# Last experts of a four-block network: slabs of 512 columns through one ring of split blocks, and the first overflow tile as a ninth run

### Which function is being tuned?

```python
def _swiglu(x, w_gate, w_up, w_down):
    return (jax.nn.silu(x @ w_gate) * (x @ w_up)) @ w_down

def _moe_swiglu(x, router_w, w_gate, w_up, w_down):       # D_FF = 2816, N_EXPERTS_2 = 8, TOP_K = 2
    t = x.reshape(B * S, D)                                # 256 x 1024
    logits = (t @ router_w).astype(jnp.float32)
    top_vals, top_idx = lax.top_k(logits, TOP_K)
    w = jax.nn.softmax(top_vals, axis=-1)
    combine = jnp.einsum('nk,nke->ne', w, jax.nn.one_hot(top_idx, N_EXPERTS_2, dtype=jnp.float32))
    out = jnp.zeros_like(t)
    for e in range(N_EXPERTS_2):
        out = out + combine[:, e:e + 1].astype(t.dtype) * _swiglu(t, w_gate[e], w_up[e], w_down[e])
    return out.reshape(B, S, D)
...
x = _layer_norm(DEEPNORM_ALPHA * x + f, ln_gain[layer, 1], ln_bias[layer, 1])
```

### What does the change do?

The last stage gets functions of its own. A run of an expert has six slabs: five of 512 hidden columns and one of 256. Gate, up and down blocks (128 x 1024 each) take turns in one ring of six split buffers, in the order gate, up, down of the slab before. All engines' programs are unrolled, over nine runs: the eight experts, and then the first overflow tile, whose expert number SyncE reads from the router's result (if there is no overflow tile the ninth run still goes over an empty selection). More overflow tiles than one still take the old path. The scatter is accumulated over all runs in PSUM banks 4 to 7, and x is scaled and added once at the end. The overflow list is made inside the first slab on VectorE. The core of the diff:

```diff
+class Wide:
+    caps, maxx, experts, runs, units, slabs, lg_bank, done = (P,), 3, 8, 9, 11, 6, 4, 1
...
+    def wide_plan(ph):
+        p = Names()
+        steps = steps_of(ph)
+        p.sequence = []
+        for i, (e, n) in enumerate(steps):
+            p.sequence += slab_blocks(ph, e, n, 0) + slab_blocks(ph, e, n, 1)
+            if i:
+                p.sequence += slab_blocks(ph, *steps[i - 1], 2)
+        p.sequence += slab_blocks(ph, *steps[-1], 2)
+        p.position = {b: k for k, b in enumerate(p.sequence)}
...
+    def wide_buffer(ph, block):
+        return plan[ph.tag].position[block] % 6
+    def wide_buffer_user(ph, block):
+        p = plan[ph.tag]
+        k = p.position[block] - 6
+        return p.sequence[k] if k >= 0 else None
...
+    def load_wide(sp, ph):
+        p = plan[ph.tag]
+        def gate_up(w, e, n):
+            for part in range(2 if full(ph, n) else 1):
+                q, fill = p.gu_slot[e, n, part]
+                old = p.gu_at.get((q, fill - 1))
+                for half in range(2):
+                    k = slice(4 * half, 4 * half + 4)
+                    if old:
+                        sp.wait_ge(*wide_low(ph, *old, 2 * half + 1))
+                    elif half == 0 and p.prev_gu[q] is not None:
+                        wait(sp, *p.prev_gu[q])
+                    if full(ph, n):
+                        sp.dma_start(B.gu[q][:, k, :], w[part][:, k, 512 * n:512 * n + 512]).then_inc(s.gu_in[q], 16)
+                if not full(ph, n):
+                    for m in range(2):
+                        sp.dma_start(B.gu[q][:, :, FC * m:FC * m + FC],
+                                     w[m][:, :, 512 * n:512 * n + FC]).then_inc(s.gu_in[q], 16)
...
+        for e in range(ph.runs):
+            if e < ph.experts:
+                which = e
+            else:
+                sp.wait_ge(sem("routed"), ph.r + 1)
+                which = sp.value_load(B.xi[0:1, 0:1], min_val=0, max_val=ph.experts - 1)
+            w = [m[ph.layer, which] for m in (ph.wg, ph.wu, ph.wd)]
+            for n in range(ph.slabs):
+                gate_up(w, e, n)
+                if before_:
+                    down(*before_)
+                before_ = (w, e, n)
+        down(*before_)
...
+    def pe_wide_gate_or_up(pe, ph, e, n, part):
+        for block in slab_blocks(ph, e, n, part):
+            b, kg = wide_buffer(ph, block), block[3]
+            pe.wait_ge(*wide_low(ph, *block))
+            for k in (2 * kg, 2 * kg + 1):
+                for m, (pa, pw) in enumerate(PASSES):
+                    mm = pe.matmul(PS[:, part, :], (B.xehi, B.xelo)[pa][e % 2][:, k, :],
+                                   (B.whi, B.wlo)[pw][:, b, (k % 2) * 512:(k % 2 + 1) * 512],
+                                   start=(k == 0 and m == 0), stop=(k == KD - 1 and m == 2), skip_group_check=True)
+            mm.then_inc(s.gu_used, 1)
+    def pe_wide_turn(pe, ph, e, n):
+        pe.wait_ge(s.h_done, units_done(ph, e, n))
+        chunks = 4 if full(ph, n) else 2
+        for c in range(chunks):
+            mm = pe.transpose(PS[:, 1, c * P:(c + 1) * P], h_wide[:, c * P:(c + 1) * P], ident)
+        mm.then_inc(s.t_done, chunks // 2)
+    def pe_wide_down(pe, ph, e, n):
+        if n == 0:
+            wait(pe, s.y_lo, ph.j0 + e)
+        pe.wait_ge(s.ht_lo, units_done(ph, e, n))
+        for block in slab_blocks(ph, e, n, 2):
+            b, k = wide_buffer(ph, block), block[3]
+            pe.wait_ge(*wide_low(ph, *block))
+            for c in range(2):
+                for m, (pa, pw) in enumerate(PASSES):
+                    mm = pe.matmul(PS[:, 2 + c, :], (hThi_wide, hTlo_wide)[pa][:, k, :],
+                                   (B.whi, B.wlo)[pw][:, b, c * 512:(c + 1) * 512],
+                                   start=(n == 0 and k == 0 and m == 0), stop=False, skip_group_check=True)
+            mm.then_inc(s.dn_used, 1)
...
+    def pe_wide_scatter(pe, ph, e):
+        pe.wait_ge(s.pickT_out, ph.j0 + e + 1)
+        pe.wait_ge(s.y_lo, ph.j0 + e + 1)
+        for t in range(NT):
+            for c in range(2):
+                for m, half in enumerate((B.yhi, B.ylo)):
+                    mm = pe.matmul(PS[:, 4 + 2 * t + c, :], B.PT[e % 2][:, t, :], half[:, c * 512:(c + 1) * 512],
+                                   start=(e == 0 and m == 0), stop=False, skip_group_check=True)
+        mm.then_inc(s.scattered, 2)
+    def pe_wide_phase(pe, ph):
+        pe_router(pe, ph)
+        pe.wait_ge(sem("x_lo"), NT * (ph.r + 1))
+        for half in range(2):
+            pe_wide_gather(pe, ph, 0, half, half)
+        pe_wide_pickT(pe, ph, 0, 2)
+        steps = steps_of(ph)
+        for i, (e, n) in enumerate(steps):
+            if i:
+                pe_wide_turn(pe, ph, *steps[i - 1])
+            if n == 0:
+                pe.wait_ge(s.xe_lo, ph.j0 + 2 * e + 2)
+                pe.wait_ge(s.pickT_out, ph.j0 + e + 1)
+            elif n in (2, 3) and e + 1 < ph.runs:
+                pe.wait_ge(s.xe_lo, ph.j0 + 2 * e + n + 1)
+            elif n == 4 and e + 1 < ph.runs:
+                pe.wait_ge(s.pickT_out, ph.j0 + e + 2)
+            pe_wide_gate_or_up(pe, ph, e, n, 0)
+            if n == 2 and e:
+                pe_wide_scatter(pe, ph, e - 1)
+            if i:
+                pe.wait_ge(s.ht_lo, units_done(ph, *steps[i - 1]))
+            pe_wide_gate_or_up(pe, ph, e, n, 1)
+            if n in (1, 2, 3) and e + 1 < ph.runs:
+                pe.wait_ge(s.silu, units_done(ph, e, n))
+                if n < 3:
+                    pe_wide_gather(pe, ph, e + 1, n - 1, 0)
+                else:
+                    pe_wide_pickT(pe, ph, e + 1, 0)
+            if i:
+                pe_wide_down(pe, ph, *steps[i - 1])
+        pe_wide_turn(pe, ph, *steps[-1])
+        pe_wide_down(pe, ph, *steps[-1])
+        pe_wide_scatter(pe, ph, ph.runs - 1)
+        pe_overflow(pe, ph)
+    def act_wide_block(act, ph, block):
+        src, landed, count = wide_raw(ph, *block)
+        act.wait_ge(landed, count)
+        old = wide_buffer_user(ph, block)
+        if old:
+            act.wait_ge(*wide_used(ph, *old))
+        nc.scalar.copy(B.whi[:, wide_buffer(ph, block), :], src).then_inc(s.dn_hi if block[2] == 2 else s.gu_hi, 1)
...
+    def act_wide_turned(act, ph, e, n, prev):
+        act.wait_ge(s.t_done, units_done(ph, e, n))
+        if prev:
+            last = slab_blocks(ph, *prev, 2)[-1]
+            act.wait_ge(*wide_used(ph, *last))
+        c = 4 if full(ph, n) else 2
+        nc.scalar.copy(hThi_wide[:, 0:c, :], PS[:, 1, 0:c * P].rearrange("p (k c) -> p k c", k=c)).then_inc(s.ht_hi, c // 2)
...
+    def act_wide_phase(act, ph):
+        act_router(act, ph)
+        steps = steps_of(ph)
+        for half in range(2):
+            act_wide_x(act, ph, 0, half, half)
+        act_wide_pickT(act, ph, 0, 2)
+        for i, (e, n) in enumerate(steps):
+            prev = steps[i - 1] if i else None
+            G, U = slab_blocks(ph, e, n, 0), slab_blocks(ph, e, n, 1)
+            D = slab_blocks(ph, *prev, 2) if i else []
+            nxt = steps[i + 1] if i + 1 < len(steps) else None
+            nG = slab_blocks(ph, *nxt, 0) if nxt else []
+            nU = slab_blocks(ph, *nxt, 1) if nxt else []
+            if prev:
+                act_wide_turned(act, ph, *prev, steps[i - 2] if i > 1 else None)
+            if n == 1 and e:
+                act_wide_y(act, ph, e - 1)
+            if U:
+                for block in U[1 if i else 2:]:
+                    act_wide_block(act, ph, block)
+                for block in D[:1]:
+                    act_wide_block(act, ph, block)
+                act_wide_silu(act, ph, e, n, prev)
+            for block in D[1:] + nG[:1]:
+                act_wide_block(act, ph, block)
+            if not U:
+                act_wide_silu(act, ph, e, n, prev)
+            if i == 0:
+                act.wait_ge(sem("routed"), ph.r + 1)
+            if e + 1 < ph.runs and n in (1, 2):
+                act_wide_x(act, ph, e + 1, n - 1, 0)
+            if e + 1 < ph.runs and n == 3:
+                act_wide_pickT(act, ph, e + 1, 0)
+            for block in nG[1:]:
+                act_wide_block(act, ph, block)
+            nD = slab_blocks(ph, e, n, 2)
+            for block in (nU + nD)[:1]:
+                act_wide_block(act, ph, block)
+        act_wide_turned(act, ph, *steps[-1], steps[-2])
+        for block in slab_blocks(ph, *steps[-1], 2)[1:]:
+            act_wide_block(act, ph, block)
+        act_wide_y(act, ph, ph.runs - 1)
+        act_overflow(act, ph)
+    def dve_wide_block(dve, ph, block):
+        b = wide_buffer(ph, block)
+        dve.wait_ge(*wide_high(ph, *block))
+        nc.vector.tensor_tensor(B.wlo[:, b, :], wide_raw(ph, *block)[0], B.whi[:, b, :].bitcast(F32),
+                                SUB).then_inc(s.dn_lo if block[2] == 2 else s.gu_lo, 1)
...
+    def dve_wide_phase(dve, ph):
+        dve_router(dve, ph)
+        steps = steps_of(ph)
```

(146 more changed lines are left out.)

271 lines of the change are left out of this document (116 added, 155 removed).

### Where does the old version spend its time?

The page is one execution under the profiler, slowest core; times in us unless marked ns, Lnnn a source line. Parts: engine busy times, 40 slices in busy tenths (PEclk is TensorE's granted clock), DMA queues, the critical chain, the costliest instruction groups (busy, mean ns, idle before and its releaser), DMA issues.

```text
span 2530.6 us, 30617 instructions
## 1 busy us (share of the span) xinstructions
PE 2328.5 (92%) x11058; PEld 1827.1 (72%) x11058; DVE 1749.7 (69%) x2151; ACT 1396.9 (55%) x1847; POOL 26.3 (1%) x39
## 2 busy tenths in 40 slices
PE   7889999798999988897999798999999999999897
PEld 5777887686788866755887466888887887788543
DVE  2578999445899974525544466998997998899302
ACT  2448888233688853313443354777776777677200
POOL 0000000000000000010000000000000000000000
PEclk9979999898899998858999898999999999999799
DMA  7369998353899963205561107999998999999584
GB/s 258 106 223 358 354 359 313 110 184 116 311 347 355 354 213 112 67 29 183 188 214 50 55 1 255 366 326 326 367 366 301 366 353 309 346 359 311 186 268 165
DMA packets 406187, 621.79 MB, mean 246 GB/s; under 512 B 11828, under 2 KB 291604, under 8 KB 406040
## 3 DMA queue, kind: packets, MB, share of 16 engines
q1 hardware_dynamic: 399328, 606.56, 69.6%
q0 software_dynamic: 3408, 11.46, 1.3%
q10 hardware_dynamic: 3304, 1.78, 0.3%
HBM read 618.71 MB, written 1.06 MB: 245 GB/s over the span
## 4 chain that ended last, share of the span: by engine, by line
PE 68%; DVE 17%; DMA 5%; issue 5%; ACT 4%; SPq 0%; DVEq 0%; ACTq 0%
PE ps L455 21%; PE ps L485 10%; DVE block_lo L1076 8%; PE ps L1671 6%; PE ps L827 4%; DMA gu_raw<-moe_w_up 4%; PE ps L1666 3%; PE ps L1450 2%; PE ps L900 2%; PE ps L842 2%; ACT block_hi L965 2%; PE ps L858 1%; DVE y_lo L1102 1%; PE ps L1678 1%; PE ps L497 1%
## 5 line engine op out<-in xcount | busy, mean ns | idle before, releaser
L665 DVE TENSOR_TENSOR gu_lo<-gu_raw,gu_hi 128x1024 fp32r<-128x1024 f32 x396 | 467.2, 1221 | 79.0 <-ACT gu_hi L574 76.0
L574 ACT CAST gu_hi<-gu_raw 128x1024 fp32r<-128x1024 f32 x396 | 395.2, 1049 | 31.0 <-PE ps L455 16.5
L1076 DVE TENSOR_TENSOR block_lo<-gu_raw,block_hi 128x1024 fp32r<-128x1024 f32 x256 | 298.4, 1217 | 9.8 <-ACT block_hi L965 8.1
L455 PE MATMUL ps<-gu_hi,xe_hi 128*128 128x512 f32 x704 | 285.2, 405 | 10.6 <-DVE gu_lo L665 7.2
L455 PE MATMUL ps<-gu_hi,xe_lo 128*128 128x512 f32 x704 | 277.2, 394 | 0.0
L455 PE MATMUL ps<-gu_lo,xe_hi 128*128 128x512 f32 x704 | 276.4, 393 | 0.0
L965 ACT CAST block_hi<-gu_raw 128x1024 fp32r<-128x1024 f32 x256 | 252.5, 1050 | 10.8 <-PE ps L827 9.5
L679 DVE TENSOR_TENSOR dn_lo<-dn_raw,dn_hi 128x1024 fp32r<-128x1024 f32 x198 | 234.6, 1218 | 18.1 <-ACT dn_hi L581 18.0
L581 ACT CAST dn_hi<-dn_raw 128x1024 fp32r<-128x1024 f32 x198 | 200.2, 1048 | 24.3 <-PE ps L485 23.8
L827 PE MATMUL ps<-block_hi,pair_x 128*128 128x512 f32 x512 | 206.0, 402 | 0.0
L827 PE MATMUL ps<-block_lo,pair_x 128*128 128x512 f32 x512 | 202.4, 395 | 0.0
(11 more groups left out here) (417 smaller groups left out, 4219.3 us busy)
## 6 DMA issues: line engine op xcount, KB each, us to landing
gu_raw<-moe_w_gate SPq DMA_DIRECT2D x99, 1024.0 KB, 7.6
gu_raw<-moe_w_up SPq DMA_DIRECT2D x99, 1024.0 KB, 10.2
dn_raw<-moe_w_down SPq DMA_DIRECT2D x99, 1024.0 KB, 11.8
gu_raw<-w_gate SPq DMA_DIRECT2D x64, 1024.0 KB, 7.6
gu_raw<-w_up SPq DMA_DIRECT2D x64, 1024.0 KB, 7.6
dn_raw<-w_down SPq DMA_DIRECT2D x64, 1024.0 KB, 7.4
gu_raw<-even_w_in SPq DMA_DIRECT2D x12, 1024.0 KB, 10.9
gu_raw<-ffn_w_gate SPq DMA_DIRECT2D x11, 1024.0 KB, 5.4
```

The lines of the kernel that those rows point to most:

```text
L455: mm = pe.matmul(gu_bank(t), left(ph, k, t, pa, b), (B.guhi, B.gulo)[pw][:, k, :], start=(k == 0 and n == 0), stop=(k == KD - 1 and n == 2 ...
L574: nc.scalar.copy(B.guhi[:, 2 * kg:2 * kg + 2, :], B.gu[q][:, 2 * kg:2 * kg + 2, :]).then_inc(s.gu_hi, 1)
L665: nc.vector.tensor_tensor(B.gulo[:, r, :], B.gu[q][:, r, :], B.guhi[:, r, :].bitcast(F32), SUB).then_inc(s.gu_lo, 1)
L1076: nc.vector.tensor_tensor(B.wlo[:, b, :], raw_block(ph, e, part, kg)[0], B.whi[:, b, :].bitcast(F32), SUB).then_inc(s.dn_lo if part == 2 e ...
```

### How fast was the old version?

| | |
|---|---|
| median of three runs | 2535.45 us |
| profiled execution, own time | 2532.43 us |
| its span in the trace | 2530.6 us |
| mean granted TensorE clock | 0.938 |
| TensorE busy | 2328.5 us (92%) |
| VectorE busy | 1749.7 us (69%) |
| ScalarE busy | 1396.9 us (55%) |
| DMA, mean over the span | 246 GB/s, 621.79 MB |

### Did it help?

New time over old: 0.9736, so faster.

The changed kernel takes 2467.08 us, the median of four runs (2465.39 to 2474.85), beside 2534.97 us of the kernel before (median of four, 2534.3 to 2537.46). The ratio is 0.9736 (95% interval 0.9715 to 0.9758). The profiled execution has a span of 2463.4 us against 2530.6, 67.2 us less, at a mean granted clock of 0.943.

The account below looks back on a forecast made before the run. TensorE was taken to bound the last experts: nine runs of 98.73 us (889), plus 5, minus 4 and 3.5, end the last product 69 us earlier; with 4 us for stalls, net about 65 us off: 2470 us, range 2457 to 2494.

Parts of the forecast that it names:

- TensorE bounds the stage: Last experts: TensorE has no idle time away from loop seams; pitch 98.73 us, VectorE about 92 of 98.7 us per run.
- The cold overflow tile: Last stage: the cold tile takes the remaining 150 us of today's phase; removed, with a ninth run like a regular expert's added.
- The hardware loop's seams: Last stage: seams cost some 12 us of today's phase of about 955 us, and are removed.
- The overflow list moved behind the first slab: Start of the last stage: moving the overflow list behind the first slab takes off about 4 us.
- Small stalls from the one ring and the shared PSUM bank: Last stage: one ring of six blocks, and up and transpose sharing a PSUM bank, give small stalls; 4 us allowed.
- The last down product: End of the ninth run: no longer hidden behind a next unit, it adds about 5 us.
- The missing last gather: End of the nine runs: the gather no longer made takes 3.5 us off.
- The last product near 2442 us: End of the nine runs: the last product ends near 2442, 69 us earlier than 2511.1.
- The tail behind it: After the last product: evicting y, one scatter and the single add into x cost about what the cold tail costs now.
- DMA can carry 351 GB/s: Last stage: DMA must carry 34.6 MB per run, 351 GB/s; the trace held 366 GB/s over 140 us.
- The rival: Last stage's 54 slabs: lagging ACT and VectorE stall TensorE 1.4 us each, clock falls; eats 75 us, 2545 us; slower 0.03.

### Why was the prediction right, and where its terms were off?

The prediction was 2470 us, 65 us below the kernel before; measured were 2467.08 against 2534.97, 67.9 us. In the traces the last stage, from VectorE's first selection behind the router to the statistics of the closing layer norm, went from 973.1 to 909.2 us, 63.9 less. The main cause of the gain is that the one overflow tile, which ran after the pipeline on a path of its own, became a ninth run of it. In the narrow-unit kernel with its loop unrolled this alone took the stage from 958.8 to 913.5 us, 45.3 us; in the changed kernel, putting the tile back on its old path gave back 43.6 us of the 63.9 that the stage had gained.

**TensorE bounds the stage, and a regular expert costs 98.7 us.** Right. The pitch after is 98.65 us, and it is 98.73 us in a narrow-unit kernel that has neither the wide slabs nor the ring of six nor the scatter in PSUM. VectorE's work fell from 130 to 121 us in a stretch of 140, and TensorE gained nothing from it; that is about 85 us for an expert, where the prediction had 92.

**The cold overflow tile: about 150 us out, one pitch in.** Right in kind, and about 6 us too large: the 45.3 us gained and the pitch of 98.7 put in are 144 us. The trace of the kernel before shows two reasons why the old path was dear. From the last regular split of y (2366.87) to the first product of the cold tile (2386.90) are 20.0 us, at a granted clock of 0.53, in which TensorE scattered the last expert and gathered the tile. Then the tile's 11 units took 124.2 us, to 2511.1, of nearly unbroken TensorE work. The rest to the statistics is 8.2 us. That is 152.5 us from the split, where one more pitch of the pipeline and its tail are 98.65 + 7.8 = 106.4. The two windows:

```profile
2366.87:2386.90 20.03, 12.57 (x47) 10.48 (x47) 5.92 (x8) 0.00 (x0) 0.00 (x0) 0.53 0.72 249
2390.00:2510.00 120.00, 116.00 (x281) 50.67 (x280) 9.34 (x22) 5.51 (x12) 0.00 (x0) 0.99 0.73 236
```

and two neighbouring groups of its products (timeline):

```profile
2437.14 3.60 PE L1440 MATMUL ps<-dn_raw,cold_hT 128*128 128x512 f32 x8
2440.57 3.60 PE L1450 MATMUL ps<-gu_raw,cold_xe 128*128 128x512 f32 x8
```

A unit has 24 matmul instructions for its 12 plain float32 products, two for each. Eight instructions take 3.43 us from start to start, so one product of 128x512 takes 0.86 us and a unit 10.3 us. The passes of a split product start about 0.227 us apart at the same clock, so that three take 0.68 us, and a unit 8.2 us. The Trainium skill, "FP8 and Floating Point Precision", section "TensorE Precision Notes", says that true float32 takes four passes through the array; 0.86 against 0.68 agrees with four against three to about 6%. In this kernel the "simple" path was thus slower even at full clock. TensorE waited 3.5 us for DMA in all 11 units, so a deeper prefetch alone would have saved little (an estimate; no run tried it, and none tried split passes on the old path).

**The hardware loop's seams, about 12 us.** The mechanism was right, the size too small. The starts of the gathers in the trace before are 606.7 us apart over six pitches, 14.3 more than 6 x 98.73, so that trace gave more than 12 from the start. Unrolling the loop alone took 14.3 us off the stage. Another 3.6 us were in the order of the raw buffers: two rounds of three in every 22 units, which the change also removed, made a buffer come round too early and the transfers late; with nine runs of narrow units the pitch went from 99.49 to 98.73 us when the buffers went round by four. Together 17.9 us where the prediction had 12. This does not change its total: it had measured the old phase as a whole, 955 us, and split it into regular pitches, seams and the cold tile, so what the seams took more the cold tile took less.

**The overflow list moved behind the first slab takes about 4 us off.** Wrong even in its sign. The first product starts 2.2 us sooner behind the selection, but the list stands on VectorE in front of the first gating of h, for which TensorE waits 4.99 us. With the list put back in front, the stage was 5.5 us shorter, 4.5 of them at its beginning. The prediction had booked the work as gone from the path, when it had moved to the next place where TensorE waits. The list itself is 3.3 us there. ScalarE stood 4.56 us for it with the next rounding, VectorE then waited 1.17 us for ScalarE, and behind the wait the granted clock was 0.72 over 6 us. Just before the list VectorE had stood idle for 3.31 us, waiting for a rounded block: the place in its program cost more than the work.

**Small stalls from the one ring and the shared PSUM bank, 4 us.** They did not come. After the first slab no idle time of TensorE shows up to the last one.

**The last down product, no longer hidden behind a next unit, adds about 5 us.** Too large. The last down products are part of the nine pitches; only a wait in front of them comes on top, and it is 0.92 us. In the kernel with the list put back in front, 885.9 us lie between the start of the first product and the end of the last down product. Nine pitches of 98.65 us less the missing last gather (3.5 us) are 884.4, so everything else adds 1.5 us, where the prediction had 5 for this term and 4 for stalls.

**The missing last gather takes 3.5 us off.** Right. The narrow-unit kernel with nine runs still made it, and it lies on the chain that ended last with 3.52 us.

**The last product near 2442 us.** It ended at 2443.1 us, but the stage began 3.4 us early in that trace. Counted from the selection, it came 64.6 us sooner (900.2 against 964.9 us), where the prediction had 69, or 65 with its 4 us of stalls. The tail behind it, forecast as equal, is 9.0 against 8.2 us.

**DMA can carry 351 GB/s.** Right: 347 to 361 GB/s in full stretches, with transfers twice as wide and the share down from 1.08 to 0.98.

**The rival: ScalarE and VectorE lag on the one ring and stall TensorE by 1.4 us in each of 54 slabs.** It did not come: only the first slab has a longer wait, and its cause is the list.

So the total was hit partly because the misses cancelled, and that was luck. From the selection to the end of the last down product the forecast's terms come to 9.9 (to the first product, as before) + 889 + 5 - 4 - 3.5 + 4 (stalls) = 900.4 us; measured were 900.2. The list was 8.5 us dearer than booked (4 not gained, 4.5 lost). Against it, 7.5 of the 9 us for the last down product and the stalls were not there, and the pitches were 0.7 us shorter over nine runs. And 3.4 us of the 67.2 between the traces belong to no change at all, but to a difference between executions in an earlier stage.

What stays open: why the untouched stages end at different times from trace to trace, why ScalarE stands at a back edge, and what the single addition into x, the ring and the slab width each give. They were not taken apart. With the overflow list made in front in both, the changed kernel's stage is 6.2 us shorter than that of the narrow-unit kernel with nine runs, and 3.5 of it is the gather that is missing.

### What carries over to other kernels?

Where one engine is busy without a gap, price a rewrite by that engine's instructions: here the wide slabs left them as they were, and the pitch went from 98.73 to 98.65 us, while the tile that ran outside the pipeline and the loop's back edges gave 60 of 64. Look first for work that stands before or behind the pipeline, and ask whether it can be one more trip of it, even in a form that looks costlier. When work is moved off the start, follow its engine to the next thing that somebody waits for, and ask who else waits for the work itself; moved bookkeeping cost 4.5 us at the start of the stage here where it was to save 4. When a forecast comes out right, check its terms all the same: here two errors of about 8 us had cancelled.

### What did the runs show of the hardware that was not expected?

A back edge of the hardware loop cost more than the stop of one engine. At the first one ScalarE stood 3.04 us, the wait went on to VectorE (3.02 us) and reached TensorE as 3.64 us; then the granted clock was 0.57 over four microseconds, near the lower of the two levels (1.2 and 2.4 GHz). The two pitches with a back edge were 106.07 and 106.45 us against 98.73. With the loop alone written out they were 100.56 and 100.05 us, so 5.5 and 6.4 us of each went with the back edge, and no wait of TensorE above 0.52 us was left from its first product to the last products of the eighth expert. The Trainium skill, "TensorE: Matmul & The Clock Gate", section "Loop structure matters more than you think", says that the loop nest decides whether the matmuls keep the full clock. The rows agree in kind: an idle time of 3.64 us stood in front of the drop. That the gap came from a back edge is what the runs here show.

At the start of the last stage the clock is low too: over the first gather and the first products of the changed kernel, 1545 to 1555 us, the granted clock was 0.52. The kernel before shows the same, 0.55 over 1548 to 1556 us.

```profile
1545.00:1555.00 10.00, 9.43 (x37) 8.41 (x37) 7.52 (x11) 2.65 (x5) 0.00 (x0) 0.52 0.73 246
```
